# Three items instead of eight ahead of the engine loop of a mixture-of-experts block, with paired 4 MB weight transfers from the fourth item on

**Trace summary.** The page is one execution under the profiler, slowest core; times in us unless marked ns, Lnnn a source line. Parts: engine busy times, 40 slices in busy tenths (PEclk is TensorE's granted clock), DMA queues, the critical chain, the costliest instruction groups (busy, mean ns, idle before and its releaser), DMA issues.

```text
span 1174.4 us, 13818 instructions
## 1 busy us (share of the span) xinstructions
PE 1120.0 (95%) x5801; PEld 565.1 (48%) x5801; DVE 338.4 (29%) x621; ACT 258.8 (22%) x405; POOL 24.0 (2%) x64
## 2 busy tenths in 40 slices
PE   9999999999999999999999999999999999999997
PEld 8999888874333333443343333333333333333332
DVE  5886556852111111221121111211112111121112
ACT  6673447631111111111111111011110111111002
POOL 2002001000000000000000000000000000000000
PEclk9999999999999999999999999999999999999999
DMA  8744436878999999999999999999999999999996
GB/s 258 291 146 143 143 144 232 341 314 358 423 430 428 427 428 432 428 432 430 429 428 430 432 431 432 431 432 429 430 430 430 433 431 432 432 430 428 422 426 253
DMA packets 43827, 442.67 MB, mean 377 GB/s; under 512 B 6269, under 2 KB 8649, under 8 KB 24586
## 3 DMA queue, kind: packets, MB, share of 16 engines
q1 hardware_dynamic: 43322, 440.77, 89.9%
q0 software_dynamic: 464, 1.31, 0.4%
HBM read 441.02 MB, written 1.05 MB: 376 GB/s over the span
## 4 chain that ended last, share of the span: by engine, by line
PE 67%; DMA 30%; ACT 1%; DVE 1%; issue 0%; SPq 0%; DVEq 0%; ACTq 0%
PE bank L1728 36%; DMA ring<-in_w_gate_up_dram 17%; DMA xyqk<-in_w_gate_up_dram 6%; PE bank L1389 5%; PE bank L1391 5%; PE bank L1390 5%; PE bank L1721 4%; PE bank L1830 4%; DMA ring<-in_w_down_dram 3%; DMA spare_vz<-in_w_gate_up_dram 3%; ACT conv L853 1%; PE bank L1792 1%; PE bank L1733 1%; DMA ring<-in_w_in_dram 1%; PE bank L1786 1%; PE bank L1672 1%
## 5 line engine op out<-in xcount | busy, mean ns | idle before, releaser
L1728 PE MATMUL bank<-ring,conv 128*64 128x512 f32 x1248 | 279.6, 596 | 10.9 <-ACT conv L853 8.8
L1255 DVE TENSOR_SCALAR conv<-bank 128x512 f32<-128x512 f32 x32 | 22.1, 692 | 673.1 <-PE bank L1728 673.1
L1728 PEld LDWEIGHTS bank<-ring,conv 128*64 128x64 f32 x1248 | 86.6, 137 | 181.7 <-issue 167.5
L1728 PE MATMUL bank<-ring,au 128*64 128x512 f32 x608 | 134.5, 594 | 11.8 <-DMA ring<-in_w_gate_up_dram 11.8
L845 ACT ACTIVATE conv<-conv 128x512 f32<-128x512 f32 x32 | 20.2, 630 | 459.9 <-DVE conv L1255 459.9
L1389 PE MATMUL bank<-ringr 128*128 128x256 f32 (+1 forms) x304 | 97.5, 321 | 0.0
L1728 PE MATMUL bank<-spare_vz,conv 128*64 128x512 f32 x416 | 93.5, 596 | 2.7 <-ACT conv L853 2.7
L1728 PEld LDWEIGHTS bank<-ring,au 128*64 128x64 f32 x608 | 42.6, 137 | 100.4 <-issue 79.7
L1728 PE MATMUL bank<-xyqk,conv 128*64 128x512 f32 x384 | 86.2, 596 | 3.2 <-ACT conv L853 2.7
L857 ACT ACTIVATE conv<-bank 128x512 f32<-128x512 f32 x31 | 18.5, 597 | 219.6 <-PE bank L1728 219.6
L1721 PE MATMUL bank<-x,xp 128*128 128x128 f32 x544 | 65.6, 275 | 0.0
(11 more groups left out here) (329 smaller groups left out, 1132.2 us busy)
## 6 DMA issues: line engine op xcount, KB each, us to landing
ring<-in_w_gate_up_dram SPq DMA_DIRECT2D x26, 4096.0 KB, 38.8
ring<-in_w_down_dram SPq DMA_DIRECT2D x36, 2048.0 KB, 38.9
ring<-in_w_gate_up_dram SPq DMA_DIRECT2D x26, 2048.0 KB, 15.1
spare_vz<-in_w_gate_up_dram SPq DMA_DIRECT2D x9, 4096.0 KB, 38.9
xyqk<-in_w_gate_up_dram SPq DMA_DIRECT2D x9, 4096.0 KB, 37.1
ring<-in_w_in_dram SPq DMA_DIRECT2D x12, 2048.0 KB, 8.7
xyqk<-in_w_down_dram SPq DMA_DIRECT2D x12, 2048.0 KB, 37.8
spare_vz<-in_w_down_dram SPq DMA_DIRECT2D x12, 2048.0 KB, 38.5
```

The source lines that it names most:

```text
L1255: V.tensor_scalar(gmin, hg[:, :], LIMIT, None, ALU.min).then_inc(s_g, 1)
L1728: ins = mm(bank[hf * SL:(hf + 1) * SL, :], lhsT[hf], rhs[hf], start=start, stop=stop)
```

**Old kernel.**

| what | value |
|---|---|
| time, median of 3 | 1174.86 us (1174.11 to 1174.96) |
| the profiled execution: time, span | 1176.12 us, 1174.4 us |
| PE busy | 1120.0 us, 95% of the span |
| DVE, ACT busy | 338.4 us, 258.8 us |
| HBM read | 441.02 MB, 376 GB/s over the span |
| chain that ended last | PE 67%, DMA 30% |
| mean granted clock of TensorE | 0.997 |

**Task.**

```python
logits = xf @ w_router + b_router
top_val, top_idx = lax.top_k(logits, 4);  gates = softmax(top_val)
# for every expert e, for the tokens that chose it:
hh  = xb @ w_gu[e] + b_gu[e]                       # w_gu[e]: 1024 x 2048, 8 MB
g_h = jnp.minimum(hh[:, :1024], 7.0)
u_h = jnp.clip(hh[:, 1024:], -7.0, 7.0)
act = (u_h + 1.0) * (g_h * jax.nn.sigmoid(1.702 * g_h))
out = (act @ w_dn[e] + b_dn[e]) * gate             # w_dn[e]: 1024 x 1024, 4 MB
# summed per token, added to h, RMS norm
```

**Patch.** The items ahead of the loop become three (`HEAD`), the passes of the loop five (`LOOPS`). The pairs of gathers are now (0,1), (2) ahead of the loop, then (3,4), (5,6), (7) in its first pass and so on; there are 19 pairs instead of 18. Item 2 closes its pair by itself. `in_pair` (not edited, shown above) begins at item `HEAD`, so that the 4 MB transfers begin with item 3 instead of item 8. The items after the loop, 28 to 31, are the same.

```diff
-HEAD = 8
+HEAD = 3
 CYCLE = 5
-LOOPS = 4
+LOOPS = 5
+HEAD_PAIRS = (HEAD + 1) // 2
 LOOP_PAIRS = (CYCLE + 1) // 2
-PAIRS = HEAD // 2 + LOOP_PAIRS * LOOPS + (NE - HEAD - CYCLE * LOOPS) // 2
+PAIRS = HEAD_PAIRS + LOOP_PAIRS * LOOPS + (NE - HEAD - CYCLE * LOOPS) // 2
...
-            return LOOP_PAIRS * m[0] + HEAD // 2 + m[1] // 2
+            return LOOP_PAIRS * m[0] + HEAD_PAIRS + m[1] // 2
 
         def side(m):
-            return m % 2 if isinstance(m, int) else m[1] % 2
+            return (m if m < HEAD else m - NE) % 2 if isinstance(m, int) else m[1] % 2
 
         def closes_pair(m):
 
-            return side(m) == 1 or not isinstance(m, int) and m[1] == CYCLE - 1
+            return side(m) == 1 or is_item(m, HEAD - 1) or not isinstance(m, int) and m[1] == CYCLE - 1
...
-            pick((2, 3))
+            pick((2, 2))
...
-            with ve.Fori(0, HEAD // 2) as a:
-                item(a * 2)
-                item(a * 2 + 1, a + 1, (a * 2 + 4, a * 2 + 5))
+            item(0)
+            item(1, 1, (3, 4))
+            item(2, 2, (5, 6))
             with ve.Fori(0, LOOPS) as i:
-                n, p = i * CYCLE + HEAD, i * LOOP_PAIRS + HEAD // 2
+                n, p = i * CYCLE + HEAD, i * LOOP_PAIRS + HEAD_PAIRS
```

**Predicted.** The prediction took the DMA engines to bound the end, although TensorE is 95% busy. A 2.3 us gap less 0.9 us for issues saved gave +1.4 us, plus 0.2 for a close pair: 1176.5 us, range 1174.4 to 1178.4 us.

**Outcome.** Change in run time: +0.30%.

| what | before | after |
|---|---|---|
| time, median of 9 each | 1174.60 us (1173.58 to 1175.07) | 1177.94 us (1176.75 to 1179.26) |
| ratio | | 1.0030, interval 1.0021 to 1.0038 |
| the profiled execution: time, span | 1176.12, 1174.4 us | 1177.62, 1175.9 us |

The changed kernel is 3.3 us slower, which is more than 0.2%. The profiled execution of the kernel before took 1176.12 us, longer than every one of its nine and 1.5 us above their median, so the two traces differ by only 1.5 us at the end; what they show has to be read place by place.

The account below looks back on a forecast made before the run.

Parts of the forecast that it names:

- The end is set by the DMA engines, so time in which the transfers stand still early reaches the end: From 640 to 1060 us DMA share is 1.00 and TensorE waits for weights; an early transfer standstill reaches the end.
- 2.3 us are lost at item 3: At item 3 the second 4 MB transfer may go only at 320.4 us, with the queue empty: 2.3 us lost.
- Ten issues save 0.9 us: Items 3 to 7 in 4 MB transfers need ten issues fewer, at about 0.09 us each: 0.9 us saved.
- The two extra gathers cost nothing at the end, as TensorE has 30.6 us of idle time later: Two more TensorE gathers before 500 us, 3.9 us in all, fit into idle PE of 640 to 1060 us: no cost.
- The later pairs have 3 us or more queued; the first of them is close, 0.2 us: Pairs of 4 MB transfers after item 3 find 3 us or more of work queued; 0.2 us for the close first one.

Follow-up runs that it names:

- the last experiment: The first two items of each pass load gate and up weights in 2 MB transfers, against the changed kernel: 1175.97 us, ratio 1.0014 to the kernel before.

**Why the forecast had the right sign and half the size.**

The forecast was 1176.5 us, +1.6 us on the 1174.86 us known of before at that time, made of +2.3 for a gap, -0.9 for ten issues saved and +0.2 for a close call; the measured difference is +3.3 us, inside the range. The chances put 0.66 on a change within 0.2% and 0.28 on slower: the likeliest case did not come.

**The main cause, shown.** The changed kernel is slower because the second 4 MB transfer of item 3 may be issued only when both of its buffers are free, and by then the DMA engines have run dry: they lost 3.6 us near 316 us, in a kernel that from 640 us on waits for its weights. With 4 MB transfers from item 3 on as the only change, the same gap of 3.5 us appeared and the kernel took 1176.62 us, 2.6 us over before. With them from item 4 on, the gap at 316 us was gone, and it took 1174.41 us, 0.4 us over.

**"The end is set by the DMA engines, so time in which the transfers stand still early reaches the end": right.** With the 4 MB transfers from item 3 on as the only change, a gap of 3.5 us at 316 us less 0.7 to 0.8 us for ten issues saved makes 2.7 to 2.8 us, and 2.6 us were measured at the end. From 640 to 1060 us the changed kernel's DMA share stayed at 1.00, with 430 GB/s.

**"2.3 us are lost at item 3": the step that failed, in size.** The order of events was forecast rightly: the next transfer was to go 0.1 us behind the landing of the first, and it went 0.2 us behind it (318.01 against 317.8 us). The price was not. It was read off another dry queue of the kernel before, at 286 to 288 us (a DMA share of 0.14), where the issue stood otherwise to the landing. These are the landing time of the transfer issued at 276.62 us, and the issue behind the gap:

```profile
ring<-in_w_gate_up_dram SPq DMA_DIRECT2D x1, 2048.0 KB, 11.5
```

```profile
287.32 0.33 SPq L499 DMA_DIRECT2D ring<-in_w_gate_up_dram  x1
```

There the next transfer went 0.8 us *ahead* of the landing at 288.1 us, and the engines lost about 1.9 us. At item 3 it went 0.2 us behind the landing, 1.0 us later in that order, so the same reading would have given 2.9 us; 3.6 us were lost. The other 0.7 us may lie in the slowest of the sixteen engines: at item 3 fifteen had closed by 315.9 us and the last at 317.4 us, in the earlier gap fifteen by 287.0 and the last at 287.6 us, with packets of 32 KB (1.2 us each) in 4 MB transfers and of 16 KB (0.6 us each) in 2 MB ones. That this is the reason is argued, not tested. When item 3 was put back to 2 MB in the changed kernel, item 4's second transfer went 0.9 us ahead of the landing and 2.2 us were lost. The Trainium skill's page "DMA: Bandwidth & Descriptors", in "Anatomy of one DMA — SWDGE (gpsimd) path", puts a fixed cost of about 2.0 us on a transfer and says that most of it is the wait for the last byte's write receipt. For this transfer, which SyncE issued and not GpSimd, the trace does not bear that out: from the last engine's closing packet to the landing only 0.4 us passed, and most of the 2 us in which the other engines were dry already was one engine still moving data.

**"Ten issues save 0.9 us": right mechanism, a little large.** The two equations behind it (72.84 MB and 33 issues in 170 us, 172.20 MB and 55 issues in 400 us) give 0.08 us an issue, not 0.09. Taking all 4 MB transfers away, 44 issues more, cost 3.5 us by the medians and 3.1 us by the ratio, 0.07 to 0.08 us an issue, so 0.7 to 0.8 us for ten; the interval of that ratio, 1.0016 to 1.0035, leaves 0.04 to 0.09 us.

**"The two extra gathers cost nothing at the end, as TensorE has 30.6 us of idle time later": not contradicted for this kernel, wrong as a rule.** With every transfer at 2 MB, the new grouping and the old took 1177.51 and 1177.50 us, with room for about a microsecond either way in their intervals. But the first of the extra gathers comes ahead of item 2's down products and delays the release of buffers by 1.8 us. When item 3 was put back to 2 MB in the changed kernel, item 4's second 4 MB transfer went at 347.96 us, the engines ran dry again (a share of 0.16 from 346 to 348 us), and the kernel took 1177.28 us. In the changed kernel itself the gap at item 3 hid this: its transfers were already 3.6 us late, so item 4's second one, issued at 346.64 us, still went 4.4 us ahead of the landing of the first at 351.0 us, and the share of 340 to 360 us is 1.00. Idle time of TensorE after 640 us pays for TensorE's work, not for a transfer that is issued later.

**"The later pairs have 3 us or more queued; the first of them is close, 0.2 us": right as far as it went.** With 4 MB transfers from item 4 on and the old grouping, the second one of item 4 went 2.5 us ahead of the landing of the first, about 0.5 us were lost there by the bytes moved (an estimate), and the 0.6 us that eight issues should have given did not come: 1174.41 us against 1173.99 us, an interval that includes no change.

**What stays open.** The changed kernel's difference is 0.7 us larger than that of the kernel with the 4 MB transfers alone (3.3 against 2.6 us); the intervals of the two ratios overlap (1.0021 to 1.0038, 1.0013 to 1.0032), so it may be nothing. The single executions speak for more: nine of eleven took 1176.4 to 1176.9 us with the 4 MB transfers alone, but only one of nine in the changed kernel, where the others took 1177.3 to 1179.3 us. In the profiled execution, a fall of TensorE's clock near the end cost 1.65 us on sixteen products, about 1.1 us of it at the end, which the trace of the kernel with the 4 MB transfers alone does not have; that would be enough, but how often it happens in its other executions was not measured. In the two kernels that mix 2 MB and 4 MB items inside a pass, 1.1 to 1.4 us are not accounted for: the one with the first item of each pass in 2 MB is 3.3 us over before with a gap that lacks 2.2 us, and the one with the first two in 2 MB is 2.1 us over with no gap and 0.7 to 0.8 us of issues. In the first of them half of the executions had a lower mean clock (0.996 or 0.997) and are the longer ones, from 1177.6 us on; the others, at 0.999, took 1176.5 to 1177.0 us.

**What to carry to other kernels.**

Joining two transfers moves the first one's issue back to the time at which the second one's buffer is free: join them only where the queue holds more work than that delay, plus some 3 us for the landing and the restart. Here the time lost and the time by which the issue went ahead of the landing add up to 2.7 to 3.4 us at each place: 3.6 us lost with the issue 0.2 us behind, 2.2 us with 0.9 us ahead, 1.9 us with 0.8 us ahead, and about 0.5 us with 2.5 us ahead. Here the queue was at its shortest early on (the 4 MB transfer issued at 302.94 us landed after 14.9 us, those of the whole kernel after 37 to 39 us in the median), and one item's delay of the first 4 MB transfers (from item 4 instead of item 3) was worth 2.2 us. Look for a dry queue in the share of DMA in stretches of a microsecond or two, not in landings, and when one is mended look at the next item for another.

**What the runs showed of the hardware.**

- A transfer lands with the slowest of the sixteen engines: of a 4 MB transfer fifteen engines had closed by 315.9 us, the last closed at 317.4 us, and it landed at 317.8 us. The data of a transfer issued into an idle queue at 318.01 us began at 318.9 us.
- An issue more costs 0.07 to 0.08 us of a full queue (3.1 to 3.5 us for 44), although the bytes are the same.
- The granted clock of TensorE fell to 1.2 GHz behind single waits for a transfer, in a kernel that keeps TensorE 95% busy: not behind waits of up to 1.83 us from 640 to 1060 us in the kernel before, but behind 1.94 us in the kernel with no 4 MB transfer and 1.98 us in the changed kernel (sixteen products in 5.35 and 5.30 us instead of 3.65 us) and behind 3.43 us at 817 us in the last experiment (granted clock 0.57 over 4 us). Such waits are not the only way to it: in the profiled execution of the kernel before it also fell at 254 us, where the longest wait since 250 us was 0.37 us (sixteen products in 3.44 us against 2.03 us after).
